# The router of an MoE layer read from the unnormalised stream, a quarter at a time, inside the output projection

## The diff under test

The residual stream is no longer normalised before the router. After each quarter ScalarE copies the piece of x into `xq`, TensorE transposes it in the next quarter (`blockT`), ScalarE copies it out (`xqT`), and TensorE adds its product with the gain-scaled router weights to the partial logits (`router_part`). The fourth quarter is done after the projection. The sum of gain times router weights (one row, "gain") and that of shift times router weights ("shift") are worked out and spread over all partitions inside the projection (`shift_and_gain`, `spread_shift_and_gain`); VectorE then forms the logits as rstd * (product - mean * gain) + shift. h2 is written by ScalarE instead of VectorE, in four passes that follow the copies of the logits and precede the exponentials. The scaling of the router weights moves to VectorE's work of the first quarter. In the expert loop two semaphores of `activate` become one. Definitions of semaphores are left out here.

```diff
@@ -176,9 +176,13 @@
         sc2_col, sh2_col, ln1g_col, ln1b_col = [place(f"col_{n}", [P, KD], at=o_hT + 135 * KB + i * 64)
                                                 for i, n in enumerate(("sc2", "sh2", "ln1g", "ln1b"))]
         fold = place("fold", [P, E], at=o_hT + 137 * KB + 128)
-        shift_row = place("shift_row", [1, E], at=o_hT + 135 * KB + 384)
+        sg_rows = place("sg_rows", [33, E], at=o_hT + 135 * KB + 384)
+        sg = place("sg", [P, 2, E], at=o_hT + 135 * KB + 512)
+        nmean = place("nmean", [P, TB], at=o_tmp + 2 * KB + 672)
+        nmr = place("nmr", [P, TB], at=o_tmp + 2 * KB + 704)
+        xq = place("xq", [P, 2, TB, COLS], at=o_hT + 24 * KB)
+        xqT = place("xqT", [P, 2, KPU, SEQ], at=o_hT + 40 * KB)
         logitT = place("logitT", [P, TB, P], at=o_tmp + 3 * KB)
-        h2T = place("h2T", [P, KD, SEQ], at=o_hT)
         rw = place("rw", [P, KD, E], at=o_tmp)
         bdown = place("bdown", [E, D], at=o_hT + 64 * KB)
         logit = place("logit", [P, TB, E], at=o_tmp + 2 * KB)
...
@@ -643,7 +648,7 @@
             pool.wait_ge(row_in["down_bias"], 32)
             chain(pool.tensor_scalar(g2_rows[:, :], g2_rows[:, :], 1.0, None, ALU.add))
             pool.tensor_tensor(bdown[:, :], bdown[:, :], g2_rows[:, :], ALU.mult).then_inc(bdown_scaled, 1)
-            pool.wait_ge(res_done, 2 * NPROJ)
+            pool.wait_ge(xqT_done, 2 * NPROJ)
             for name, dst in (("ln1g", ln1g), ("ln1b", ln1b)):
                 pool.dma_start(dst[:, :], A[name.replace("ln1", "ln1_")][0, :].partition_broadcast(P)).then_inc(row_in["ln1"], 16)
             pool.wait_ge(logit_done, 2)
...
@@ -895,6 +900,45 @@
             for n in range(NPROJ):
                 project(n)
 
+            def shift_and_gain():
+
+                pe.wait_ge(cols_made, 1)
+                pe.wait_ge(row_in["router"], 32)
+                for k in range(KD):
+                    pe.matmul(bank[0:1, 7, 0:E], shift_col[:, k:k + 1], rw[:, k, :], start=(k == 0), stop=False)
+                    pe.matmul(bank[32:33, 7, 0:E], gain_col[:, k:k + 1], rw[:, k, :], start=(k == 0), stop=(k == KD - 1))
+                pe.matmul(bank[0:1, 7, 0:E], ones[0:1, 0:1], rb_row[:, :], start=False, stop=True).then_inc(shift_done, 1)
+
+            def spread_shift_and_gain():
+
+                pe.wait_ge(shift_copied, 2)
+                pe.wait_ge(sums_copied, 4)
+                pe.matmul(bank[:, 6, 0:E], ones[0:1, :], sg_rows[0:1, :], start=True, stop=True).then_inc(shift_done, 1)
+                pe.wait_ge(shift_done, 2)
+                pe.matmul(bank[:, 6, E:2 * E], ones[32:33, :], sg_rows[32:33, :], start=True, stop=True).then_inc(shift_done, 1)
+
+            def blockT(n):
+
+                if n:
+                    pe.wait_ge(xqT_copied, 2 * n)
+                for tb in range(TB):
+                    pe.wait_ge(xq_made, 2 * n + tb + 1)
+                    for kk in range(KPU):
+                        last = T(bank[:, 4 + tb, kk * P:(kk + 1) * P], xq[:, n % 2, tb, kk * P:(kk + 1) * P])
+                    last.then_inc(xqT_done, 1)
+
+            def router_part(n):
+
+                pe.wait_ge(rw_scaled, 1)
+                pe.wait_ge(fold_made, 1)
+                pe.wait_ge(shift_copied, 3)
+                pe.wait_ge(xqT_copied, 2 * n + 2)
+                for tb in range(TB):
+                    for kk in range(KPU):
+                        last = pe.matmul(bank[kk * E:(kk + 1) * E, 7 - tb, 0:P], rw[:, KPU * n + kk, :],
+                                         xqT[:, n % 2, kk, tb * P:(tb + 1) * P], start=(n == 0), stop=(n == NPROJ - 1))
+                if n == NPROJ - 1:
+                    last.then_inc(logitT_done, 1)
 
             for n in range(NPROJ):
                 if n == 0:
...
@@ -903,6 +947,17 @@
                 if n >= 2:
                     pe.wait_ge(res_done, 2 * (n - 1))
                 for u in range(4):
+                    if n == 1 and u == 1:
+                        shift_and_gain()
+                    if n and u == 2:
+                        blockT(n - 1)
+                    if n == 2 and u == 1:
+                        spread_shift_and_gain()
+                    if n == 3 and u == 1:
+                        router_part(0)
+                        router_part(1)
+                    if n == 3 and u == 3:
+                        router_part(2)
                     if n == 0 and u == 2:
                         mergedT(NPROJ - 1)
                     if n == 0 and u == 3:
...
@@ -922,35 +977,11 @@
                     sum_rows(3, 6)
 
 
-            pe.wait_ge(cols_made, 1)
-            pe.wait_ge(row_in["router"], 32)
-            for k in range(KD):
-                pe.matmul(bank[0:1, 7, 0:E], shift_col[:, k:k + 1], rw[:, k, :], start=(k == 0), stop=False)
-            pe.matmul(bank[0:1, 7, 0:E], ones[0:1, 0:1], rb_row[:, :], start=False, stop=True).then_inc(shift_done, 1)
-
-            pe.wait_ge(res_done, 2 * NPROJ)
-            pe.wait_ge(shift_copied, 1)
-            for tb in range(TB):
-                for b in range(4):
-                    if b % 2 == 0:
-                        pe.wait_ge(h2_done, 2 * tb + b // 2 + 1)
-                    for i in range(4):
-                        k = 4 * b + i
-                        last = T(bank[:, 4 * tb + b, i * P:(i + 1) * P], h2[:, tb, k * P:(k + 1) * P])
-                    last.then_inc(h2T_done, 1)
-            pe.wait_ge(rw_scaled, 1)
-            pe.wait_ge(fold_made, 1)
-            for tb in range(TB):
-                pe.wait_ge(h2T_copied, 4 * (tb + 1))
-                for k in range(KD):
-                    q = k % 4
-                    last = pe.matmul(bank[q * E:(q + 1) * E, 4 * tb, 0:P], rw[:, k, :], h2T[:, k, tb * P:(tb + 1) * P],
-                                     start=(k < 4), stop=(k >= KD - 4))
-                last.then_inc(logitT_done, 1)
+            blockT(NPROJ - 1)
+            router_part(NPROJ - 1)
             for tb in range(TB):
                 pe.wait_ge(logitT_copied, tb + 1)
-                pe.matmul(bank[:, 1, tb * E:(tb + 1) * E], logitT[:, tb, :], fold[:, :], start=True, stop=False)
-                pe.matmul(bank[:, 1, tb * E:(tb + 1) * E], ones[0:1, :], shift_row[:, :], start=False, stop=True).then_inc(logit_done, 1)
+                pe.matmul(bank[:, 1, tb * E:(tb + 1) * E], logitT[:, tb, :], fold[:, :], start=True, stop=True).then_inc(logit_done, 1)
 
             pe.wait_ge(mask_done, 1)
             pe.matmul(bank[:, 1, 2 * E:3 * E], tri_excl[:, :], mask[:, 0, :], start=True, stop=True)
...
@@ -1101,6 +1132,8 @@
                 pe.matmul(bank[:, 5 + i % 2, :], combT[:, tb * P:(tb + 1) * P],
                           bdown[:, n * COLS:(n + 1) * COLS], start=True, stop=True).then_inc(bias_done, 1)
 
+            pe.wait_ge(h2_done, 4)
+            pe.wait_ge(shift_copied, 3)
             gather(0, [0, 1], (6, 7))
             pe.wait_ge(tok_copied, 1)
             gate_and_up(0, 0, 0)
...
@@ -1357,26 +1390,56 @@
                     act_.wait_ge(mT_done, 2 * n + b + 1)
                     copy(mT_hi[:, 4 * n + 2 * b:4 * n + 2 * b + 2, :], bank[:, 4 * (n % 2) + b, :]).then_inc(mT_copied, 1)
 
+            def quads(row):
+                return row.rearrange("q (u p k) -> q u k p", k=KPU, p=P)
+
+            def block_out(n):
+                if n >= 2:
+                    act_.wait_ge(xqT_done, 2 * (n - 1))
+                for tb in range(TB):
+                    act_.wait_ge(res_done, 2 * n + tb + 1)
+                    copy(xq[:, n % 2, tb, :].rearrange("q (u k p) -> q u k p", u=1, k=KPU), quads(x[:, tb, n * COLS:(n + 1) * COLS])
+                         ).then_inc(xq_made, 1)
+
+            def blockT_out(n):
+                for tb in range(TB):
+                    act_.wait_ge(xqT_done, 2 * n + tb + 1)
+                    copy(xqT[:, n % 2, :, tb * P:(tb + 1) * P], bank[:, 4 + tb, :].rearrange("p (k c) -> p k c", k=KPU)
+                         ).then_inc(xqT_copied, 1)
+
             for i in range(2, 8 * NPROJ):
                 if 4 < i < 4 * NPROJ + 4 and i % 4 == 3:
                     mT_out(i // 4 - 1)
+                if i > 5 * NPROJ and i % 4 == 2:
+                    block_out(i // 4 - NPROJ - 1)
+                if i >= 6 * NPROJ and i % 4 == 0:
+                    blockT_out(i // 4 - NPROJ - 2)
+                if i == 6 * NPROJ:
+                    act_.wait_ge(shift_done, 1)
+                    copy(sg_rows[0:1, :], bank[0:1, 7, 0:E]).then_inc(shift_copied, 1)
+                    copy(sg_rows[32:33, :], bank[32:33, 7, 0:E]).then_inc(shift_copied, 1)
                 if i == 6 * NPROJ + 3:
                     sums_out(3, 6)
+                if i == 7 * NPROJ:
+                    act_.wait_ge(shift_done, 3)
+                    copy(sg[:, :, :], bank[:, 6, 0:2 * E].rearrange("p (s e) -> p s e", s=2)).then_inc(shift_copied, 1)
                 hi(HALVES * GM + 2 * i)
                 hi(HALVES * GM + 2 * i + 1)
```

(67 more changed lines are left out.)

## The program it belongs to

```python
def layer_norm(x, g, b):
    mu = jnp.mean(x, axis=-1, keepdims=True)
    var = jnp.mean(jnp.square(x - mu), axis=-1, keepdims=True)
    return (x - mu) * lax.rsqrt(var + LN_EPS) * g + b
...
def moe_ffn(h, router_w, router_b, w_gate, b_gate, w_up, b_up, w_down, b_down):
    logits = h @ router_w + router_b
    top_v, top_i = lax.top_k(logits, TOP_K)              # 4 of 32
    top_w = jax.nn.softmax(top_v, axis=-1)
    combine = jnp.sum(jax.nn.one_hot(top_i, N_EXPERTS) * top_w[..., None], axis=-2)
    for e in range(N_EXPERTS):
        g = jnp.minimum(h @ w_gate[e] + b_gate[e], SWIGLU_LIMIT)
        u = jnp.clip(h @ w_up[e] + b_up[e], -SWIGLU_LIMIT, SWIGLU_LIMIT)
        act = g * jax.nn.sigmoid(SWIGLU_ALPHA * g) * (u + 1.0)
        out = out + combine[..., e:e + 1] * (act @ w_down[e] + b_down[e])
    return out
...
        h = x * (1.0 + sc1) + sh1
        mix = hybrid_mixer(h, ...)                        # ends in merged @ w_o
        x = layer_norm(DEEPNORM_ALPHA * x + (1.0 + g1) * mix, ln1_g[l], ln1_b[l])
        h = x * (1.0 + sc2) + sh2
        ffn = moe_ffn(h, router_w[l], ...)
        x = layer_norm(DEEPNORM_ALPHA * x + (1.0 + g2) * ffn, ln2_g[l], ln2_b[l])
```

## Baseline

| | |
|---|---|
| median of three runs | 1787.67 us |
| profiled execution, its span | 1788.8 us |
| TensorE busy | 1643.9 us (92%) |
| VectorE busy | 958.9 us (54%) |
| ScalarE busy | 506.6 us (28%) |
| bytes moved, mean rate | 638.83 MB, 357 GB/s |
| chain that ended last | PE 83%, DVE 7%, DMA 6% |
| a ScalarE pass over 128x1024 (L1144) | 1060 ns |
| last projection matmul issued, first gather matmul | 739.4 us, 760.67 us |
| logits copied to SBUF (L1860) | 756.01 us |

### Its profile

One profiled execution on the slowest core, in us unless ns is written; L12 is line 12 of the kernel. 1 busy time (PEld: TensorE's weight loads), 2 busy tenths in 40 slices (PEclk: granted clock), 3 DMA queues, 4 the chain that ended last, 5 costly groups with the idle time before them and its releaser, 6 DMA issues.

```text
span 1788.8 us, 22692 instructions
## 1 busy us (share of the span) xinstructions
PE 1643.9 (92%) x8135; PEld 951.9 (53%) x8135; DVE 958.9 (54%) x1304; ACT 506.6 (28%) x862; POOL 80.6 (5%) x127
## 2 busy tenths in 40 slices
PE   1189999999988999889999999999999999999983
PEld 1168878788867887644443444344443444344441
DVE  6987888775766866642334343433334333434227
ACT  2034444553534433322211221122211221122121
POOL 4000000100001000200000000000000000000000
PEclk8589999999989999999999999999999999999996
DMA  9989999996767756788999999999999999999963
GB/s 396 422 292 348 378 341 331 338 354 221 270 215 244 277 198 235 281 319 315 426 427 427 427 427 427 426 428 427 427 427 427 427 427 427 427 427 427 425 274 127
DMA packets 132147, 638.83 MB, mean 357 GB/s; under 512 B 12179, under 2 KB 13651, under 8 KB 68323
## 3 DMA queue, kind: packets, MB, share of 16 engines
q1 hardware_dynamic: 117408, 562.07, 78.0%
q0 software_dynamic: 10736, 72.68, 11.2%
q10 hardware_dynamic: 3954, 3.41, 0.6%
HBM read 635.99 MB, written 2.14 MB: 357 GB/s over the span
## 4 chain that ended last, share of the span: by engine, by line
PE 83%; DVE 7%; DMA 6%; issue 1%; ACT 1%; ACTq 1%; DVEq 0%; SPq 0%
PE bank L1021 24%; PE bank L1068 12%; PE bank L704 10%; PE bank L705 10%; PE bank L706 10%; PE bank L998 7%; PE bank L1055 4%; DMA late<-in_w_up 4%; DVE acc L1492 3%; PE bank L660 3%; DMA raw<-in_w_ada 2%; DMA raw<-in_w_proj_a 1%; PE bank L1010 1%; DVE raw_lo L1535 1%; PE bank L810 0%
## 5 line engine op out<-in xcount | busy, mean ns | idle before, releaser
L1948 DVE SCALAR_TENSOR_TENSOR out_acc<-bank,comb,out_acc 128x512 f32<-128x512 f32 x264 | 185.8, 745 | 426.3 <-PE bank L1055 426.3
L705 PE MATMUL bank<-raw_lo,hT_hi 128*128 128x512 f32 x704 | 278.4, 395 | 0.0
L1068 PE MATMUL bank<-late,act 128*64 128x512 f32 x1056 | 251.8, 608 | 1.5 <-DVE act L1966 1.5
L1391 ACT ACTIVATE tok_ab<-bank,shift_col,gain_col 128x128 f32<-128x128 f32 (+1 forms) x288 | 106.5, 450 | 348.9 <-PE bank L998 310.2
L1021 PE MATMUL bank<-raw,tok_b 128*64 128x512 f32 x816 | 186.3, 598 | 0.2
L1144 ACT ACTIVATE w_hi_a<-raw 128x1024 fp32r<-128x1024 f32 x104 | 109.9, 1060 | 236.1 <-PE bank L706 155.6
L1021 PE MATMUL bank<-raw,tok_ab 128*64 128x512 f32 x768 | 173.9, 594 | 0.0
L1535 DVE TENSOR_TENSOR raw_lo<-raw,w_hi_a 128x1024 fp32r<-128x1024 f32 x104 | 128.3, 1247 | 84.5 <-ACT w_hi_a L1144 84.5
L1144 ACT ACTIVATE w_hi_b<-raw 128x1024 fp32r<-128x1024 f32 x104 | 109.7, 1061 | 155.4 <-PE bank L706 148.3
L1535 DVE TENSOR_TENSOR raw_lo<-raw,w_hi_b 128x1024 fp32r<-128x1024 f32 x104 | 128.9, 1257 | 41.7 <-ACT w_hi_b L1144 40.9
L705 PEld LDWEIGHTS bank<-raw_lo,hT_hi 128*128 128x128 f32 x704 | 132.9, 189 | 30.0
(11 more groups left out here) (304 smaller groups left out, 1843.7 us busy)
## 6 DMA issues: line engine op xcount, KB each, us to landing
late<-in_w_down SPq DMA_DIRECT2D x132, 1024.0 KB, 18.4
raw<-in_w_gate SPq DMA_DIRECT2D x99, 1024.0 KB, 16.6
raw<-in_w_up SPq DMA_DIRECT2D x99, 1024.0 KB, 18.6
raw<-in_w_in SPq DMA_DIRECT2D x72, 1024.0 KB, 7.1
raw<-in_w_ada POOLq DMA_DIRECT2D x36, 1024.0 KB, 6.0
late<-in_w_gate SPq DMA_DIRECT2D x33, 1024.0 KB, 16.3
late<-in_w_up SPq DMA_DIRECT2D x33, 1024.0 KB, 18.3
raw<-in_w_ada SPq DMA_DIRECT2D x32, 1024.0 KB, 7.1
```

Source lines behind the costliest of these rows:

```text
L705: pe.matmul(o, a_hi, lo, start=False, stop=False)
L1068: last = pe.matmul(bank[half * SLOTS:(half + 1) * SLOTS, 2 + n // 2, :], act[:, c, :], ring[GU + c][:, n, :], start=(c == 0), stop=(c == F ...
L1391: last = act_.activation(dst(k), src[:, :, c, :], ACT.Identity, scale=gain_col[:, k:k + 1], bias=shift_col[:, k:k + 1])
L1948: dve.scalar_tensor_tensor(out=o, in0=bank[:, banks[half], :], scalar=comb[:, tb, bass.ds(X, 1)], in1=o, op0=ALU.mult, op1=ALU.add).then_i ...
```

## On the chip

The edit cost 0.84% of the run time.

The changed kernel takes 1802.45 us (median of 6 runs, 1799.94 to 1807.33), the kernel before 1788.24 us in the runs beside it. The ratio is 1.0084, with an interval of [1.0069, 1.0099]: slower by 12 to 18 us. The forecast was 1789.9 us in 1784 to 1794.

A forecast was written before the change was run, and what follows sets the result against it. The prediction took TensorE to bound the stretch where the change acts. The projection 7.6 us later and the gather's 5.3 us gain made it net 2.3 us slower: 1789.9 us, range 1784 to 1794.

The forecast's parts named there:

- 7.6 us more in the projection: Output projection: transposes 3.0 us, router products at most 1.4, small products 2.2, spreading and one wait about 1; 7.6 us later.
- 5.3 us less in the tail: Tail after the projection: the first gather starts at about 755.4 instead of 760.7 us, 5.3 us gained.
- That TensorE bounds the projection, and each added product lengthens it: Output projection: TensorE has no idle time between matmuls, so each instruction put there lengthens the stretch; together 7.6 us later.
- Spreading them and one wait for the columns, about 1 us: Output projection: spreading the small products for shift and gain, with one wait for the columns, adds about 1 us.
- That the exponentials stand behind four normalising passes on ScalarE: Tail: four passes of about 1.06 us each from 747 us precede the exponentials; weights there at about 753.8 us.
- That a shift of the first gather reaches the end: From about 900 us on transfers and TensorE are full, so a shift in the first gather's start reaches the end whole.
- The merged semaphore: Expert loop: it takes one wait from VectorE, off the path while the transfers are full.

## Review

### Why the prediction was wrong

The main cause of the 14 us is the placement of two small pieces of work in TensorE's program. The output projection, which kept TensorE busy without a gap, grew by 15.8 us (79.36 to 95.12 us, from ScalarE's copy of the last transposed rows to the last projection matmul). With the products for shift and gain and their spreading moved two units of weights later, all work kept, it took 86.22 us: 8.9 of the 15.8 us were waits and the low clock behind them. The other 6.9 us are the added products. The tail from the last projection matmul to the first gather, which was to pay for this, became 1.0 us shorter only. The forecast had 7.6 us more in the projection and 5.3 us less in the tail. It missed the first by 8.2 us and the second by 4.3 us, and these 12.5 us are the miss of the whole.

- **That TensorE bounds the projection, and each added product lengthens it: right.** I summed the transposes, router products and small products to 6.6 us, with the spreading and one wait in about 1 us more; with the waits taken out by placement the projection was 6.9 us longer than before. That the sums lie so close is in part luck. I had 3.0 us for the transposes, 1.4 for the router products and 2.2 for the small products. In the traces three blocks of transposes at 0.79 us make 2.4 us, router products 1.0 and 0.6 us, the small products 1.3 us and the spreading 0.8 us, which is 6.1 us; the remaining 0.8 us is not traced to single instructions, some of it at the returns to the projection matmuls.
- **"Spreading them and one wait for the columns, about 1 us": this step failed.** There were two waits, 4.5 and 2.0 us, the spreading took 0.8 us, and low clock followed. Most of the waiting stood in the trace of the kernel before: from the place of the small products in TensorE's program to the last column it has 2.9 us, as VectorE first splits two halves of weights, and from the place of the spreading to the end of the copy of the sums 1.6 us. ScalarE's program has that copy two units of weights further on than the spreading that waits for it. The rest, 1.6 and about 0.3 us, came with the change's own copies, two on ScalarE ahead of the weight copies which the splits wait for: they wait for the residual, take 1.13 us each and moved the next weight copy 3.2 us later, the columns 1.6 us. This division is read from the traces; no run leaves the copies alone out. Moved by two units, each wait disappeared and none took its place, with the columns ready no sooner: they were late only because they were asked for early.
- **The clock was left out.** TensorE stood still for 4.5 us, and the granted clock was 0.56 over the next 6 us: the small products took 2.0 us instead of the 1.3 us they take at full clock, and nine projection matmuls 3.7 us instead of 2.1. The page "TensorE: Matmul & The Clock Gate" of the Trainium skill, in its Part 1, says that the engine runs at one of two levels, 1.2 GHz when idle and 2.4 GHz when busy; the trace agrees, with 0.50 and 1.00 of full clock. So the first wait cost 4.5 + 0.7 + 1.6 = 6.8 us, and with the second of 2.0 us that is 8.8 of the 8.9 us.
- **That the exponentials stand behind four normalising passes on ScalarE: right, and mis-sized.** I took 1.06 us for a pass, from copies of the same size that read in order; it measured 2.19 us, 8.48 us for the four. These passes read every fourth element, 16 bytes apart. With the passes reading in order and the rest unchanged one took 1.23 us and the tail was 16.43 us long, close to the 16.0 us that the prediction's times make; with the strided read it was 20.27 us. VectorE did the same regrouping in the kernel before at 1.21 us a pass, so on the other engine, with the same stride, the pass takes 0.98 us more. The copies into xq, strided as well, take 1.13 us for 512 elements, and one of them stands in the tail. The page "SBUF — State Buffer" of the Trainium skill says, in the section on the DMA port swizzle, that the memory has lines of 16 bytes and "each access that crosses to a new line pays a penalty"; ScalarE's pass agrees with that. The page counts a stride of 4 fp32 among the free ones, and there the measurement decides: at this stride a pass took 2.19 us against 1.23 us in order. Whether VectorE's 1.21 us holds a penalty too isn't shown, as no run has its pass in order.
- **That a shift of the first gather reaches the end: right within the scatter.** The two stretches make 14.8 us and the medians of that comparison 14.2. With only the first placement mended they make 10.4 and the time was 9.7 us over the kernel before; with both 5.9 and 6.2; with both and ordered passes 2.0 and 2.05. The one that strays is the run with ordered passes alone, 11.0 against 14.3 (12.3 between the means of its runs), and its interval reaches from 8 to 17 us.
- **The merged semaphore: right, nothing.** On the kernel before, alone, it gave a ratio of 1.000 [0.9991, 1.001].

With both placements later and ordered passes the time is 1789.48 us, near the 1789.9 us that was predicted of the change. That is no kernel to use, since it leaves out the regrouping that the experts need; with it kept and the placements mended the time is 1793.66 us, 6.2 us over the kernel before. Even without these costs it isn't faster: the work was moved out of a stretch in which TensorE was half idle (12.43 of 21.26 us busy) into one in which it had no idle time at all. What stays open: the profiled executions also differ behind the first gather, 1028.1 us to the end before and 1032.1 us in the changed kernel. 2.7 of these 4.0 us lie in the last two turns of the expert loop (74.2 us before, 76.9 us in the changed kernel); but with all three edits these two turns took 74.0 us, and the medians agree with the two stretches without them. One trace of each doesn't tell more.

### What to carry to other kernels

Before work is put into a stretch that an in-order engine fills without a gap, read from the trace of before when its last input is ready and when the engine gets to that place (here that gave 2.9 and 1.6 us of the 6.5 us waited), then add what the change's own new instructions put in front of that input. Place it where the last input is long there; two units later cost nothing here. Count the added instructions at their full time, since nothing hides them, and compare that with what really leaves the other stretch. When a pass moves to another engine, take its time from a row with the same access pattern on that engine, and see what now queues behind it.

### What the runs showed of the hardware

- ScalarE's 128x1024 pass took 2192 ns reading every fourth fp32 and 1230 ns reading in order, with the same scale and bias operands; VectorE's took 1212 ns with the stride (no run has it without).
- The same wait of 2.0 us of TensorE was followed by full clock in the changed kernel (matmuls every 0.23 us), and again with ordered passes alone; with the small products moved it was followed by the lower level (every 0.43 us for 5.4 us). TensorE had been busy at full clock for the 9.6 us ahead of it there. What a short wait costs can't be read from its length alone: taking out the first wait, which had cost 6.8 us, gave back 4.0 us, since 2.8 us came up at the second. Each is one profiled execution, so whether the earlier wait decides this, or it falls differently from one execution to the next, isn't shown.
- A switch of ScalarE's function table took 1.28 us in the chain, with the next instruction 0.01 to 0.02 us behind it.
